# Loads, first products and layer norm at the head of a two-layer streaming kernel, reordered

### What is the reference?

```python
def gmlp_mixer(h, w_in, ln_g, ln_b, w_s, b_s, w_out):
    uv = jax.nn.gelu(h @ w_in, approximate=False)      # 256 x 4096
    u, v = jnp.split(uv, 2, axis=-1)
    v = layer_norm(v, ln_g, ln_b)
    v = v.reshape(B, nb, GMLP_BLOCK, GMLP_GROUPS, GMLP_GROUP_DIM)
    w = jnp.where(chunk_causal_mask(GMLP_BLOCK)[None], w_s, 0.0)
    mixed = jnp.einsum('gts,bnsgc->bntgc', w, v) + b_s.T[None, None, :, :, None]
    return (u * mixed.reshape(B, S, GMLP_DIM)) @ w_out

# layer 0:  h = rms_norm(x, norm_mix[0]);  x = x + gmlp_mixer(h, ...)
```

### What does the change do?

x is loaded in a left and a right half of its columns, and the two halves of unit 0 go between them. Unit 0 is split in four pieces, so that products with features 0 to 511 start ahead of the right half of x; x's right half is transposed between products. Products of two constant tiles (`spin`) run on TensorE before the first transposes and before the first weights. The side loads of GpSimd's queue wait for units 0, 2, 3, 4 and 5 to land, and those of the second layer for the use of units 0 to 7. VectorE does the layer norm's scale and shift itself, in two passes for each token tile ((v - mean) x scale, then x rstd + shift), with the split of unit 11 between the tiles; GpSimd's four passes go. The transposes of the spatial weights move one step later, and the wait for the square sum moves behind unit 0.

```diff
--- before.py
+++ after.py
@@ -109,6 +109,10 @@
 
     def slot_of(u):
         return u % EARLY if u < U_MOE else moe_slot(u - U_MOE)
+
+    def not_counted(slot):
+
+        return 16 if slot == slot_of(0) else 0
 
     early_uses = [len([u for u in range(U_MOE) if u % EARLY == s]) if s < EARLY else 0 for s in range(SLOTS)]
 
@@ -286,8 +290,11 @@
         lo_ready = sem("lo_ready")
         unit_used = sem("unit_used")
 
-        x_in = sem("x_in_tile_0")
-        x_in2 = sem("x_in_tile_1")
+        x_in = sem("x_in_left")
+        x_in2 = sem("x_in_right")
+        first_in = sem("first_in")
+        first_hi = sem("first_hi")
+        first_lo = sem("first_lo")
         sums = sem("sums")
         mix_rows_in = sem("mix_rows_in")
         gain_rows_in = sem("gain_rows_in")
@@ -324,7 +331,6 @@
         h_ready = sem("h_ready")
 
         v_gelu = sem("v_gelu")
-        v_normed = sem("v_normed")
         v_ready = sem("v_ready")
         u_gelu = sem("u_gelu")
         mixed = sem("mixed")
@@ -454,9 +460,12 @@
                 for dst, src in unit_parts(*unit):
                     sp.dma_start(dst(raw[:, s, :]), src).then_inc(landed[s], 16)
 
-            sp.dma_start(x[:, 0, :], A["x"][0, 0:P, :]).then_inc(x_in, 16)
-            sp.dma_start(x[:, 1, :], A["x"][0, P:2 * P, :]).then_inc(x_in2, 16)
-            for u in range(U_MOE):
+            x_src = A["x"][0].rearrange("(t p) n -> p t n", p=P)
+            sp.dma_start(x[:, :, 0:CW], x_src[:, :, 0:CW]).then_inc(x_in, 16)
+            for (dst, src), arrived in zip(unit_parts(*units[0]), (first_in, landed[0])):
+                sp.dma_start(dst(raw[:, 0, :]), src).then_inc(arrived, 16)
+            sp.dma_start(x[:, :, CW:], x_src[:, :, CW:]).then_inc(x_in2, 16)
+            for u in range(1, U_MOE):
                 if u >= EARLY:
                     sp.wait_ge(unit_used, u - EARLY + 1)
                 load(slot_of(u), units[u])
@@ -507,16 +516,22 @@
                 n_rows = src.shape[0] * src.shape[1] // P
                 pool.dma_start(dst[r0:r0 + n_rows, :], src.rearrange("j (k p) -> (j k) p", p=P)).then_inc(arrived, 16)
 
-            pool.dma_start(w_s[:], A["ga_w_s"][0].rearrange("g t s -> t g s")).then_inc(spatial_in, 16)
+            pool.wait_ge(landed[0], 16)
             for j, name in enumerate(("norm_ffn", "norm_ple")):
                 rows(rows_c, 2 * KD * j, A[name], gain_rows_in)
             rows(rows_a, 0, A["mb_conv_w"][0], rows_in)
             for j, name in enumerate(("mb_conv_b", "mb_norm_g", "mb_skip")):
                 rows(rows_a, KI * (CONV + j), A[name], rows_in)
+
+            pool.wait_ge(landed[slot_of(2)], 32)
+            pool.dma_start(w_s[:], A["ga_w_s"][0].rearrange("g t s -> t g s")).then_inc(spatial_in, 16)
+            pool.wait_ge(landed[slot_of(3)], 32)
+            pool.dma_start(ln_g[:], A["ga_ln_g"][0].partition_broadcast(P)).then_inc(ln_in, 16)
+            pool.wait_ge(landed[slot_of(4)], 32)
+            pool.dma_start(ln_b[:], A["ga_ln_b"][0].partition_broadcast(P)).then_inc(ln_in, 16)
+            pool.wait_ge(landed[slot_of(5)], 32)
             pool.dma_start(b_s[:], A["ga_b_s"][0].rearrange("g t -> (g t)").partition_broadcast(P)
                            .rearrange("p (g t) -> p g t", g=G)).then_inc(spatial_in, 16)
-            pool.dma_start(ln_g[:], A["ga_ln_g"][0].partition_broadcast(P)).then_inc(ln_in, 16)
-            pool.dma_start(ln_b[:], A["ga_ln_b"][0].partition_broadcast(P)).then_inc(ln_in, 16)
 
             link(g.affine_select(out=tri_incl[:], in_=ones[:], compare_op=ALU.is_ge, fill=0.0, base=0,
                                  pattern=[[1, P]], channel_multiplier=-1))
@@ -541,17 +556,12 @@
             pool.wait_ge(spatial_in, 32)
             g.memset(w_s[0:64, :, 64:P], 0.0).then_inc(consts_ready, 1)
 
+            pool.wait_ge(unit_used, U_GIN + 8)
             for j, name in enumerate(("mb_wq", "mb_wk", "mb_wv")):
                 pool.dma_start(qkv_w[:, j, :, :], A[name][0].rearrange("(c n) i d -> (n i) c d", n=32)).then_inc(mlstm_in, 16)
             pool.dma_start(w_gate[:], A["mb_w_gate"][0].rearrange("(k p) n -> p k n", p=P)).then_inc(mlstm_in, 16)
             pool.dma_start(b_gate[:], A["mb_b_gate"]).then_inc(mlstm_in, 16)
             pool.dma_start(router[:], A["fe_router"][0].rearrange("(k p) e -> p k e", p=P)).then_inc(router_in, 16)
-
-            pool.wait_ge(ln_in, 32)
-            for t in range(NT):
-                pool.wait_ge(v_normed, t + 1)
-                link(g.tensor_tensor(v[:, t, :], v[:, t, :], ln_g[:], ALU.mult))
-                g.tensor_tensor(v[:, t, :], v[:, t, :], ln_b[:], ALU.add).then_inc(v_ready, 1)
 
             pool.wait_ge(mlstm_in, 16 * 5)
 
@@ -593,7 +603,7 @@
 
                 while hi_next[0] < end:
                     u = hi_next[0]
-                    act.wait_ge(landed[slot_of(u)], 32 * (uses_before(u) + 1))
+                    act.wait_ge(landed[slot_of(u)], 32 * (uses_before(u) + 1) - not_counted(slot_of(u)))
                     if u >= HIS:
                         act.wait_ge(unit_used, u - HIS + 1)
                     for half in HALVES:
@@ -605,7 +615,7 @@
                 if r:
                     act.wait_ge(x_ready, NT * r - 1)
                 else:
-                    act.wait_ge(x_in, 16)
+                    act.wait_ge(x_in2, 16)
                 a.activation(xn[:, 0, :], x[:, 0, :], ACT.Square, accum_out=ss[:, 0:1]).then_inc(squares, 1)
 
             def turn_hi_pair(r, g0, kp):
@@ -623,14 +633,23 @@
                 n = src.shape[0] * src.shape[1] // P
                 act.dma_start(dst[r0:r0 + n, :], src.rearrange("j (k p) -> (j k) p", p=P)).then_inc(arrived, 16)
 
+            def first_unit_hi(half, arrived):
+
+                act.wait_ge(arrived, 16)
+                c0 = 2 * CW * half
+                a.copy(whi[:, 0, c0:c0 + CW], raw[:, 0, c0:c0 + CW]).then_inc(first_hi, 1)
+                a.copy(whi[:, 0, c0 + CW:c0 + 2 * CW], raw[:, 0, c0 + CW:c0 + 2 * CW]).then_inc(hi_ready, 1)
+
             rows(rows_b, 0, A["norm_mix"], mix_rows_in)
-            normalise(XR_GMLP)
             act.wait_ge(prep_turned, 1)
             a.copy(vec_b[:, 0:2 * KD], ps[1][:, 0:2 * KD]).then_inc(gains_copied, 1)
             act.wait_ge(gains_copied, 1)
             turn_hi_pair(XR_GMLP, 0, 0)
+            first_unit_hi(0, first_in)
             turn_hi_pair(XR_GMLP, 0, 1)
-            split_hi(1)
+            first_unit_hi(1, landed[0])
+            hi_next[0] = 1
+            normalise(XR_GMLP)
             turn_hi_pair(XR_GMLP, 0, 2)
             turn_hi_pair(XR_GMLP, 0, 3)
 
@@ -852,7 +871,7 @@
                         while hi_next[0] < end + o * FU:
                             j = hi_next[0]
                             s = moe_slot(j)
-                            act.wait_ge(landed[s], e * (32 * FU // SLOTS) + 32 * (early_uses[s] + j // SLOTS + 1))
+                            act.wait_ge(landed[s], e * (32 * FU // SLOTS) + (32 * (early_uses[s] + j // SLOTS + 1) - not_counted(s)))
                             act.wait_ge(unit_used, e * FU + (U_MOE + j - HIS + 1))
                             for half in HALVES:
                                 a.copy(whi[:, (U_MOE + j) % HIS, half], raw[:, s, half]).then_inc(hi_ready, 1)
@@ -1009,11 +1028,21 @@
                     ins.then_inc(x_ready, 1)
 
 
+            def first_unit_lo(half):
+
+                c0 = 2 * CW * half
+                for q, (done, ready) in enumerate(((first_hi, first_lo), (hi_ready, lo_ready))):
+                    cs = slice(c0 + q * CW, c0 + (q + 1) * CW)
+                    dve.wait_ge(done, half + 1)
+                    d.tensor_tensor(wlo[:, 0, cs], raw[:, 0, cs], whi[:, 0, cs].bitcast(F32), ALU.subtract).then_inc(ready, 1)
+
             dve.wait_ge(ident_ready, 1)
             dve.wait_ge(gains_copied, 1)
             turn_lo_pair(0, 0, 0)
+            first_unit_lo(0)
             turn_lo_pair(0, 0, 1)
-            split_lo(1)
+            first_unit_lo(1)
+            lo_next[0] = 1
             turn_lo_pair(0, 0, 2)
             turn_lo_pair(0, 0, 3)
             split_lo(2)
@@ -1027,19 +1056,28 @@
                 link(ins)
                 split_lo(U_GIN + 2 * i + 5)
                 if i == 2:
-                    dve.wait_ge(prep_turned, 5)
+                    dve.wait_ge(prep_turned, 3)
                     d.tensor_copy(vec_b[:, 2 * KD:], ps[4][:, 256:256 + 4 * KD]).then_inc(prep_copied, 1)
                     d.tensor_copy(vec_a[:], ps[4][:, 0:(CONV + 3) * KI]).then_inc(prep_copied, 1)
+                    spread_rstd(0)
+                if i == 3:
+                    dve.wait_ge(prep_turned, 5)
                     d.tensor_copy(w_sT[:, 0:4, :].rearrange("p g t -> p (g t)"), ps[5][:]).then_inc(prep_copied, 1)
                     d.tensor_copy(w_sT[:, 4:8, :].rearrange("p g t -> p (g t)"), ps[6][:]).then_inc(prep_copied, 1)
-                    spread_rstd(0)
             for t in range(NT):
```

(59 more changed lines are left out.)

### What does the profiler show before the change?

The page is one execution under the profiler, slowest core; times in us unless marked ns, Lnnn a source line. Parts: engine busy times, 40 slices in busy tenths (PEclk is TensorE's granted clock), DMA queues, the critical chain, the costliest instruction groups (busy, mean ns, idle before and its releaser), DMA issues.

```text
span 1525.7 us, 21313 instructions
## 1 busy us (share of the span) xinstructions
PE 1449.8 (95%) x7319; PEld 1226.7 (80%) x7319; DVE 1164.5 (76%) x1512; ACT 892.2 (58%) x1149; POOL 93.4 (6%) x104
## 2 busy tenths in 40 slices
PE   6989999999899999979999999999999999999996
PEld 4888778887799988868878888788788887887875
DVE  4676654455765467879899899898998989989976
ACT  4424443444533333447777677777777777777763
POOL 4050000000031240010000000000000000000000
PEclk9999999999989899989999999999999999999998
DMA  9734555555423121569999999999999999999931
GB/s 294 247 137 159 161 179 184 187 185 193 138 84 111 56 83 56 169 225 366 342 350 352 338 341 369 324 348 339 346 360 325 350 361 330 351 340 344 367 140 42
DMA packets 265081, 380.48 MB, mean 249 GB/s; under 512 B 11776, under 2 KB 215232, under 8 KB 264768
## 3 DMA queue, kind: packets, MB, share of 16 engines
q1 hardware_dynamic: 262784, 373.34, 72.6%
q0 software_dynamic: 1088, 3.74, 0.8%
q10 hardware_dynamic: 1152, 2.63, 0.5%
HBM read 378.62 MB, written 1.05 MB: 249 GB/s over the span
## 4 chain that ended last, share of the span: by engine, by line
PE 84%; DVE 10%; ACT 2%; DMA 2%; issue 2%; SPq 0%; DVEq 0%; ACTq 0%
PE bank L1459 25%; PE bank L1461 24%; PE bank L1460 24%; DVE weights_lo L924 3%; PE bank L1880 2%; DMA raw_weights<-in_ga_w_in 2%; DVE weights_lo L1396 2%; PE bank L1704 1%; PE bank L1926 1%; PE bank L1689 1%; DVE hT_lo L985 1%; PE bank L1779 1%; ACT weights_hi L858 1%; PE bank L1691 1%; PE bank L1584 0%
## 5 line engine op out<-in xcount | busy, mean ns | idle before, releaser
L1396 DVE TENSOR_TENSOR weights_lo<-raw_weights,weights_hi 128x1024 fp32r<-128x1024 f32 x526 | 615.7, 1221 | 61.6 <-ACT weights_hi L858 57.6
L858 ACT CAST weights_hi<-raw_weights 128x1024 fp32r<-128x1024 f32 x526 | 525.6, 1054 | 121.1 <-PE bank L1461 119.6
L1459 PE MATMUL bank<-weights_hi,gathered_hi 128*128 128x512 f32 x704 | 275.2, 391 | 0.1
L1461 PE MATMUL bank<-weights_lo,gathered_hi 128*128 128x512 f32 x704 | 275.2, 391 | 0.0
L1460 PE MATMUL bank<-weights_hi,gathered_lo 128*128 128x512 f32 x704 | 274.4, 390 | 0.0
L924 DVE TENSOR_TENSOR weights_lo<-raw_weights,weights_hi 128x1024 fp32r<-128x1024 f32 x184 | 233.0, 1313 | 42.2 <-ACT weights_hi L600 41.2
L600 ACT CAST weights_hi<-raw_weights 128x1024 fp32r<-128x1024 f32 x184 | 183.1, 1053 | 74.3 <-PE bank L1461 56.8
L1459 PE MATMUL bank<-weights_hi,hiddenT_hi 128*128 128x512 f32 x440 | 180.7, 411 | 0.0
L1461 PE MATMUL bank<-weights_lo,hiddenT_hi 128*128 128x512 f32 x440 | 173.0, 393 | 0.0
L1460 PE MATMUL bank<-weights_hi,hiddenT_lo 128*128 128x512 f32 x440 | 171.3, 389 | 0.0
L1459 PEld LDWEIGHTS bank<-weights_hi,gathered_hi 128*128 128x128 f32 x704 | 132.3, 188 | 27.9 <-DVE weights_lo L1396 0.6
(11 more groups left out here) (279 smaller groups left out, 1763.2 us busy)
## 6 DMA issues: line engine op xcount, KB each, us to landing
raw_weights<-in_fe_w_gate SPq DMA_DIRECT2D x176, 512.0 KB, 4.6
raw_weights<-in_fe_w_up SPq DMA_DIRECT2D x176, 512.0 KB, 5.6
raw_weights<-in_fe_w_down SPq DMA_DIRECT2D x176, 512.0 KB, 4.8
raw_weights<-in_ga_w_in SPq DMA_DIRECT2D x32, 512.0 KB, 11.4
raw_weights<-in_mb_w_in SPq DMA_DIRECT2D x32, 512.0 KB, 4.4
raw_weights<-in_fd_w_gate SPq DMA_DIRECT2D x22, 512.0 KB, 4.0
raw_weights<-in_fd_w_up SPq DMA_DIRECT2D x22, 512.0 KB, 5.0
raw_weights<-in_fd_w_down SPq DMA_DIRECT2D x22, 512.0 KB, 4.2
```

Of the source, the lines that this page charges most:

```text
L858: a.copy(whi[:, (U_MOE + j) % HIS, half], raw[:, s, half]).then_inc(hi_ready, 1)
L1396: d.tensor_tensor(wlo[:, s, half], raw[:, s, half], whi[:, (U_MOE + j) % HIS, half].bitcast(F32), ALU.subtract).then_inc(lo_ready, 1)
L1459: m.matmul(o, sh, mh, start=start, stop=False, **kw)
L1461: return m.matmul(o, sh, ml, start=False, stop=stop, **kw)
```

### How fast was the old version?

| | |
|---|---|
| median of 3 runs | 1518.52 us (1517.83 to 1518.63) |
| profiled execution | 1527.53 us, span 1525.7 us |
| busy, share of span | TensorE matmul 95%, VectorE 76%, ScalarE 58%, GpSimd 6% |
| chain that ended last | TensorE 84%, VectorE 10%, ScalarE 2%, DMA 2% |
| DMA in the first 48 us | 15.04 MB, of it weights 11.27 MB, GpSimd's software queue 3.74 MB; rate 380 to 417 GB/s in most slices |
| slowest side load to land | layer-norm shift, 1024 KB, 13.4 us after its issue |
| matmuls of the first unit | start every 0.43 us from 14.08 to 19.20 us, every 0.23 us from 19.78 us |
| VectorE's weight splits, 128x1024 | 4 in 4.61 us from 102.18 us; one in about 1.18 us |

### Faster or slower?

Run time went down by 1.1%.

The change makes the kernel faster: 1501.49 us median against 1518.58 us for the kernel before on the same chip, ratio 0.9886 with a 95% interval of 0.9867 to 0.9906. Timed a second time on one chip, beside another kernel, the changed kernel had 1498.33 us, ratio 0.9858 (0.9839 to 0.9877). The two together put the gain near 19 us.

The account below looks back on a forecast made before the run. It took TensorE to be bound by what arrives, not its own work, where the change acts. Gains of 11.5 at the start and 10.2 in the layer norm, less 1.7, gave 20.0 us: 1498.5 us, range 1493.5 to 1504.

Parts of the forecast that it names:

- Weights late behind side loads: Kernel start: TensorE's waits of 1.95 and 2.81 us for units 1 and 2 go, 4.8; low clock, 1.7.
- First product at 8.0 instead of 13.52 us by half of x and half a unit: Kernel start: first product 5.5 us earlier, less 1.8 for transposes that move between products: 3.7 us.
- the constant products: Before the first unit: they keep TensorE busy; its 13 slow products cost 2.6 us, half credited: 1.3.
- GpSimd's passes beside VectorE's splits: Layer norm: TensorE's waits of 3.21 and 3.54 us go, 6.8; low clock after them, 3.4; together 10.2.
- The sum: Start 11.5 and layer norm 10.2 make 21.7, less 1.7 for small new waits: 20.0 us; later stages move up whole.
- The loss that was feared: Late row and spatial loads hold TensorE for 13.4 us, VectorE's extra 7 us fall on the path: 1527 us; slower 0.03.

### Why was the prediction right, and where it was not?

The forecast was 1498.5 us, 1493.5 to 1504; the kernel took 1501.49 us (1498.33 in a second timing). The direction, the total and the two main causes named were right. The shares of the steps were not: one came out larger than forecast and two smaller, and that their sum fits so well is in part luck.

- **Main cause.** Two of the change's parts make the gain: holding back GpSimd's side loads until the first weight units have landed, and taking the layer norm's scale and shift off GpSimd. A kernel with these two alone took 1500.11 and 1501.34 us in two timings, the changed kernel 1501.49 and 1498.33, the kernel before 1518.58. With the side loads at the start again the changed kernel took 1512.91 us, with the layer norm back on GpSimd 1511.24 us.
- **Weights late behind side loads** (forecast: the waits of 1.95 and 2.81 us for units 1 and 2 go, with 1.7 us of low clock after them, 6.5 in all). Right in kind, and mis-sized: with the two main parts alone the last layer-norm statistics, which come ahead of all that the layer norm's part touches, start 9.6 and 10.8 us earlier in two traces. Left out of this step was that the first unit, too, is late behind the side loads. In the kernel before, ScalarE begins the rounding of units 0, 1 and 2 as they land, at 11.12, 21.58 and 30.17 us; with the two parts alone it begins unit 0 at 8.44 us without a wait for the load. In the changed kernel TensorE waits only 0.67 and 0.36 us for units 1 and 2. The 3.2 MB of first-layer loads delay unit 1: with them alone at the start again TensorE waited 7.32 us for it. The second layer's loads, 0.5 MB mostly in rows of 16 to 64 bytes, do harm of another kind, put down to their rows though row length was not varied by itself: with the first layer's loads at the start, the DMA moved 185 GB/s from 20 to 31 us when these came behind them, and 387 GB/s when they were held back. The forecast counted bytes and did not see this. The Trainium skill, "DMA: Bandwidth & Descriptors", Specifications, asks for transfers of at least 512 bytes for line rate. The trace agrees, with 185 against 387 GB/s.
- **First product at 8.0 instead of 13.52 us by half of x and half a unit** (forecast: 3.7 us, and 1.3 us by the constant products). This step was credited with too much. The first product did come at 8.42 us and all of the first unit's products ran at the 2.4 GHz level, one every 0.23 us, where only half of that had been credited. But with the side loads held back and x and unit 0 loaded as before, without constant products, it came at 10.85 us already: 2.7 of the 5.1 us belong to the side loads. What the halves of x, the pieces of unit 0 and the constant products add is 2.7 and 1.0 us at the last layer-norm statistics, in two pairs of traces, and 4.9 and 2.9 us at the first output product. In the time it is not told apart from nothing: the changed kernel was 3.0 us faster than the one without these parts when timed side by side and 1.4 us slower in the first timings, and over eight executions of each the means are 1500.3 and 1500.5 us. The early start also needs the loads behind it: with the side loads at the start again, the first product stood at 8.59 us and TensorE then waited 7.96 us for unit 1.
- **GpSimd's passes beside VectorE's splits** (forecast: 10.2 us, of them 6.8 of waits and 3.4 of low clock). The mechanism was right, the size too large: from the last layer-norm statistics to the first output product 8.25 us are won, and 6.1 and 6.4 with the two main parts alone. Four splits fell from 19.42 to 4.62 us, and VectorE's own four passes of 2.35 us cost as estimated (2.4). Left out was the order behind them: scaling u, its GELU and the next rounding on ScalarE follow VectorE's last pass, and TensorE waits 1.41 us at 81.03; with the two main parts alone it waits 2.25 and 2.27 us, and 13 or 14 products behind that wait are spaced as at the low clock. With the layer norm back on GpSimd the four splits took 20.50 us. The Trainium skill, "SBUF — State Buffer", Who interferes with whom, says that a VectorE instruction with two SBUF inputs contends with a GpSimd instruction that reads SBUF. The trace agrees: a split begun at 78.84 us, inside a GpSimd pass that ended at 83.37, ended at 84.46, about one split's time (1.2 us) after the pass.
- **The sum.** At the first output product the traces show 20.54 us (12.29 ahead of the last layer-norm statistics, 8.25 behind), the forecast was 11.5 and 10.2 less 1.7, that is 20.0. The stages behind move up, as forecast. The first timing gave 17.1 us, the second 20.5. Between executions of the changed kernel the time differs by 4 to 5 us, and in the second layer, which the change does not touch, the granted clock from 440 to 570 us was 0.97 and 0.93 in two profiles of it.
- **The loss that was feared** (row and spatial loads, started late, holding TensorE) did not come: the first layer's side loads started up to 30.79 us into the kernel and no wait of TensorE for them is in the trace.

### What carries over to other kernels?

Look first at what the queues carry in front of the weights that TensorE waits for: side loads that are needed later belong behind them, and loads in rows of a few bytes belong outside any stretch in which the DMA is the limit. A pass on GpSimd is not free beside VectorE work with two operands in on-chip memory: here taking 22 us of GpSimd passes onto VectorE, for 9.4 us of its time instead of the 2.6 us of the normalisation alone, made VectorE finish sooner, since four of its splits fell from 19.42 to 4.62 us. When the head of a kernel has been shortened, check at the end that the time follows, with enough executions to see it under the differences of the clock.

### What did the runs show of the hardware that was not expected?

Half a megabyte of loads in short rows halved what all queues together moved for about 10 us: 185 GB/s with it and 387 GB/s without, all else alike. In these runs the clock at the first unit differed with what TensorE had done just before. In the changed kernel five products of constant tiles (1.73 to 4.23 us) and four more (6.39 to 7.45 us), with transposes between, came ahead, TensorE stood for 0.98 us, and the first unit's products were spaced 0.23 us, as at the 2.4 GHz level, from the first one on. Without the nine they were spaced 0.43 us until 12.85 us, and unit 1 started at 17.80 instead of 15.72 us. With the nine, but 3.88 us of standing before the first product at 11.70 us, the products from 12.55 to 15.54 us were at 0.43 us again. And a wait often, but not always, brought the clock down for the products behind it. The same wait of 1.41 us in the u stage put the first output product 28.56 us behind it in the changed kernel, and 30.04 us behind it with all side loads at the start, where products were spaced 0.21 instead of 0.12 us from 93.79 to 97.19 us.
